# Context tiles ahead of latent tiles in the first layer's attention

## The chip, the cores and the metric

The kernel runs on one core of a Trainium2 chip, as one program that the host launches once. The metric is the device time of one execution in microseconds (us). Engines are named as in the profile: PE is TensorE (products and transposes, into PSUM), PEld its weight loads, DVE is VectorE, ACT is ScalarE, POOL is GpSimd, SP is SyncE, which here only issues loads. Each engine runs its own instructions in order and waits on semaphores.

## The reference, cut to what matters

A two-layer backbone works on 512 latent tokens and 256 context tokens of width 1024. Each layer modulates and normalises the tokens, projects them into four head groups (neighbourhood attention, a convolution, grouped-query attention, differential attention), joins these by one output projection, and then runs an expert-choice feed-forward network of 16 experts. The context stream is needed only as long as another layer follows:

```python
for l in range(DEPTH):
    need_ctx = l < DEPTH - 1
    sh1, sc1, g1, sh2, sc2, g2 = jnp.split((cond @ w_mod[l] + b_mod[l])[:, None, :], 6, axis=-1)
    ...
    y, yc = token_mixers(u, uc, w_in[l], ..., need_ctx)
    h = h + g1 * (y @ w_out[l])
    ...
    if need_ctx:
        hc = hc + g1c * (yc @ w_out[l])
```

So in the first layer the attention has latent and context queries, in the second latent ones alone. A latent query sees latent keys and all 256 context keys (the neighbourhood heads a window of the latent ones, with a position bias); a context query sees the 256 context keys. The results of different query tiles do not depend on one another.

## The kernel before, in words

**Layers.** The program's layer index `l` is 0 and 1; the texts say layer 1 and layer 2. Everything is float32.

**Query tiles and pairs.** Queries are cut in tiles of 128: four latent tiles (`lat`), two context tiles (`ctx`, layer 1 alone). For each tile there are eight pairs in a fixed order, `A_PAIRS` = G, D, D, G, N, D, D, N (G grouped-query, D differential, N neighbourhood). A pair is two score matrices of 128 queries. Layer 1 has 48 pairs, numbered in the order in which they are worked, layer 2 has 32. A latent pair of kind G or D has 768 keys, of kind N 512 or 640, a context pair has 256.

**The stages of a pair.** PE makes the scores (L748) in PSUM banks 0 to 2 (context: 0 and 1). DVE copies them negated into one of eight buffers `ex` and finds the minimum (L1608; for latent N pairs L1603 and L1604, which add the bias table). PE may start the next pair's scores only when DVE has done both halves (`s_max`), but for two of the four latent products, which `s_half` lets through. ACT takes the exponential (L1236). DVE makes the factors (L1619 to L1628), POOL multiplies (L1838, after `s_rec`; it signals `p_norm`). PE transposes the weights in groups of up to four 128-blocks, called fills (L769), into banks 3 to 6; ACT or DVE copies each out to `pt` (L1245, L1635). PE multiplies with the values (L785) into bank 7, for two heads at a time: one of 36 value groups, or quads. ACT copies that out (L1251). A quad needs three fills for a latent tile (two for N pairs with 512 keys) and one for a context tile.

**The order on each engine** is written as lists of steps with a time in units of one pair, sorted. Scores of pair p stand at p - 0.57, fills 2.54 and value groups 4.8 behind their pair, evacuations of the outputs 7.61 behind. So work of up to some eight pairs is in flight.

**The modulation blocks.** `w_mod` is read in blocks of 2 MB. Blocks 8 to 12 ("late") are multiplied during layer 1's attention: products (L540), a copy out, a pick by a small product (L551), an addition on DVE (L1425). Blocks 8 to 11 stand at pairs 0 to 3 and use banks 5 and 6, which the third and fourth fill need too; the fifth, block 12, uses bank 2, which latent scores occupy, and stands at 34.8, in the context tiles.

**Loads.** SP issues the loads (L470) in one fixed order into ring slots; it waits for each slot until PE has released what was there (L520). The order around the attention is bias table, blocks 8 to 12, two blocks of the output projection, blocks 13, 14, 15 and so on. Block 11 takes block 8's slot, block 12 takes block 9's, block 13 takes block 12's, and block 14 takes the bias table's, which DVE frees after the last biased pair. Blocks 15 and 16 wait for the squares of the differential heads' norm, right behind the attention. POOL adds a mask to the bias table once (`bias_done`).

**What follows.** The last outputs are awaited, ACT squares the differential heads' outputs, and PE's next product (L802) opens their norm; then comes the output projection (L809).

Of the kernel before, what the change touches and what calls it, by code (L numbers as in the profile page):

```python
# [31 lines left out]
TL, TC = LAT // P, CTX // P  # L32
# [88 lines left out]
def program(nc, a, out):  # L121

    ctx = ExitStack()
    with ctx:
# [12 lines left out]
        mod = sb("mod", [P, LAYERS, 48, 2])  # L137
# [214 lines left out]
        A_PAIRS = (("G", 0), ("D", 0), ("D", 1), ("G", 1), ("N", 0), ("D", 2), ("D", 3), ("N", 1))  # L352
# [32 lines left out]
        for l in range(LAYERS):  # L385
            at_l = Attention()
            at_l.base = dict(totals)
            tiles = [("lat", t) for t in range(TL)] + [("ctx", t) for t in range(TC if l == 0 else 0)]
            at_l.pairs = [(kind, g, where, t) for where, t in tiles for kind, g in A_PAIRS]
            at_l.heads = [(p, i) for p, (kind, _, _, _) in enumerate(at_l.pairs) for i in range(1 if kind == "D" else 2)]  # L390
            at_l.quads = [(2 * q, at_l.pairs[at_l.heads[2 * q][0]][2:], QUAD_OUT[q % 6]) for q in range(len(at_l.heads) // 2)]
            at_l.fills, at_l.fills_of = [], []
            for q, (h0, _, _) in enumerate(at_l.quads):
                n = (2 * len(key_tiles(at_l.pairs[at_l.heads[h0][0]])) + 3) // 4
                at_l.fills_of.append(range(len(at_l.fills), len(at_l.fills) + n))
                at_l.fills += [(q, j, "DVE" if (j == 1 if n > 1 else q % 2) else "ACT") for j in range(n)]
            at_l.rec_of, n = {}, 0
            for p, (kind, _, _, _) in enumerate(at_l.pairs):
                for i in range(1 if kind == "D" else 2):
                    n += 1  # L400
                    at_l.rec_of[p, i] = n
            totals["own"] += sum(2 if x[0] == "D" or (x[0] == "N" and x[2] == "lat") else 0 for x in at_l.pairs)
            totals["pairs"] += len(at_l.pairs)
            totals["lat"] += 8 * TL
            totals["units"] += 2 * len(at_l.pairs)
            totals["recs"] += n
            totals["heads"] += len(at_l.heads)
            totals["fills"] += len(at_l.fills)
            totals["quads"] += len(at_l.quads)
            for owner, key in (("ACT", "by_act"), ("DVE", "by_dve")):  # L410
                totals[key] += sum(f[2] == owner for f in at_l.fills)
            A.append(at_l)
# [95 lines left out]
        def _(pe):  # L508
# [87 lines left out]
            for l in range(LAYERS):  # L596
# [126 lines left out]
                steps += [(fill_at(f) + 2.54, "turn", i) for i, f in enumerate(at_l.fills)]  # L723
                steps += [(pair_at(q) + 4.8, "values", q) for q in range(len(at_l.quads))]
                if l == 0:
                    steps += [(x - 0.45 - 0.07 * (x == 3), "mod", x) for x in range(4)] + [(34.8, "mod", 4)]
                    steps += [(x + 0.45 + 0.15 * (x == 3), "pick", x) for x in range(4)] + [(35.8, "pick", 4)]
                for _, what, i in sorted(steps):
                    if what == "scores":
                        kind, g, where, t = at_l.pairs[i]  # L730
# [12 lines left out]
                        for n, (x, k0, k1, c0) in enumerate(cuts):  # L743
                            r0, rn = rows[x]
                            if n == 3:

                                pe.wait_ge(s["s_half"], s0["lat"] + i + 1)
                            mm = pe.matmul(psf[:, c0:c0 + k1 - k0], qk[r0:r0 + rn, qt, q0:q0 + P], qk[r0:r0 + rn, kt, k0:k1],  # L748
                                           start=True, stop=True, tile_position=(r0, 0))
                            if n == 0 and where == "lat":  # L750
                                mm.then_inc(s["s_half"], 1)
# [634 lines left out]
        def _(dve):  # L1386
# [75 lines left out]
            for l in range(LAYERS):  # L1462
# [116 lines left out]
                    steps += [(p + 2.31, "inverse", (p, 0))] if kind == "D" else [(p + 1.43 + 0.01 * i, "inverse", (p, i)) for i in range(2)]  # L1579
                steps += [(fill_at(f) + 4.76, "turned", i) for i, f in enumerate(at_l.fills) if f[2] == "DVE"]  # L1580
                if l == 0:
                    steps += [(x + 2.07, "pick", x) for x in range(4)] + [(36.1, "mod", 4), (37.1, "pick", 4)]
                for _, what, i in sorted(steps, key=lambda x: x[0]):
                    if what == "top":
                        p, x = i // 2, i % 2
# [10 lines left out]
                                hd = at_l.heads.index((before // 2, before % 2))  # L1596
                                dve.wait_ge(s["t_mm"], s0["fills"] + turned_last(at_l, hd) + 1)
                        if kind == "N" and where == "lat":
                            if p < 8:
                                dve.wait_ge(sig["bias_done", l], since("bias_done", l) + 1)  # L1600
                            off, kn = NA_TABLE[t], NA_KEYS[t][1]
                            src, ctx_src = (psf[:, 2 * LAT * x:2 * LAT * x + kn], psf[:, LAT + CTX * x:LAT + CTX * x + CTX])
                            own(dve.tensor_scalar(dst[:, kn:kn + CTX], ctx_src, -1.0, 3.0e38, ALU.mult, ALU.min, accum_out=low))  # L1603
                            dve.tensor_tensor_reduce(dst[:, 0:kn], src, bt[:, 2 * g + x, off:off + kn], -1.0, low,  # L1604
                                                     ALU.add, ALU.min, low).then_inc(s["s_max"], 1)
                        else:
                            kn = TOK if where == "lat" else CTX
                            dve.tensor_scalar(dst[:, 0:kn], src, -1.0, 3.0e38, ALU.mult, ALU.min,  # L1608
                                              accum_out=low).then_inc(s["s_max"], 1)
# [411 lines left out]
```

## Time and profile before

| what | value |
|---|---|
| median of three runs | 2106.33 us |
| lowest and highest | 2102.73 and 2106.6 us |
| the profiled execution's own time | 2109.61 us |
| its span, first to last instruction | 2107.8 us |
| mean granted PE clock | 0.968 |
| busy: PE, DVE, ACT, POOL | 1944.1, 675.9, 508.3, 344.5 us |

The profile is of one execution. Its rows give times from the start of the span. Busy time is the union of an engine's instructions; matmuls are pipelined, so a busy PE is not at its peak. A row of the timeline merges instructions of one kind that follow each other; in brackets stand the idle time before it and what ended it. The granted clock is a share of 2.4 GHz; 0.50 is 1.2 GHz.

### The profile page before, as it was taken

How to read it: one execution, taken by the hardware profiler on the slowest of the kernel's cores; microseconds unless marked ns; L12 is line 12 of the kernel's file. 1: busy time of each engine (PE TensorE's matmuls, PEld its weight loads, DVE VectorE, ACT ScalarE, POOL GpSimd, SP SyncE). 2: the span in 40 equal slices, each digit the busy share in tenths (PEclk: the TensorE clock that was granted, in tenths of full speed). 3: DMA queues.
4: the chain of work that ended last, by engine and by line, in shares of the span. 5: the costliest groups of instructions: out<-in, count | busy, mean ns of one | idle time of the engine just before them, and what ended most of it. 6: DMA issues, size and time to landing. Idle time of an engine off the chain costs nothing.

```text
span 2107.8 us, 40919 instructions
## 1 busy us (share of the span) xinstructions
PE 1944.1 (92%) x18270; PEld 1262.0 (60%) x18270; DVE 675.9 (32%) x1327; ACT 508.3 (24%) x1124; POOL 344.5 (16%) x200
## 2 busy tenths in 40 slices
PE   6999999989879999999999999989894999998897
PEld 4656667655546666766665755557642666655554
DVE  3085368762520000000002325268735011111112
ACT  4001246650402111211111311236612111110112
POOL 0004037740000111001110005037700000000000
PEclk9999999999989999999999799989997999999998
DMA  9431140041499999999996312110046899999995
GB/s 402 168 146 40 40 200 1 2 160 40 185 385 420 404 400 410 406 410 399 395 388 271 136 49 75 40 41 1 1 160 252 340 427 427 427 427 426 426 428 216
DMA packets 44779, 525.48 MB, mean 249 GB/s; under 512 B 5248, under 2 KB 6272, under 8 KB 14528
## 3 DMA queue, kind: packets, MB, share of 16 engines
q1 hardware_dynamic: 36176, 492.21, 56.5%
q0 software_dynamic: 6992, 25.43, 3.8%
q10 hardware_dynamic: 1440, 5.24, 0.6%
q8 instruction: 145, 2.38, 0.4%
q14 instruction: 26, 0.21, 0.0%
HBM read 506.88 MB, written 15.99 MB: 248 GB/s over the span
## 4 chain that ended last, share of the span: by engine, by line
PE 70%; DMA 11%; DVE 6%; issue 5%; PEld 3%; POOL 2%; ACT 2%; ACTq 0%; SPq 0%; DVEq 0%; PEldq 0%; POOLq 0%
PE ps L943 14%; PE ps L626 12%; PE ps L937 9%; PE ps L949 7%; PE ps L809 7%; PE ps L644 4%; DMA arena<-in_w_exp 4%; PE ps L748 4%; PE ps L1004 2%; PE ps L769 2%; POOL arena L1838 2%; DMA u<-in_w_exp 2%; PE ps L785 2%; DMA ring<-in_w_exp 2%; DVE arena L1608 1%
## 5 line engine op out<-in xcount | busy, mean ns | idle before, releaser
L626 PE MATMUL ps<-u,ring 128*128 128x512 f32 (+1 forms) x800 | 276.9, 507 | 0.0
L1838 POOL TENSOR_SCALAR arena<-arena,rsum 128x768 f32<-128x768 f32 (+3 forms) x120 | 216.6, 1821 | 284.1 <-DVE rsum L1628 237.5
L626 PEld LDWEIGHTS ps<-u,ring 128*128 128x128 f32 x800 | 151.7, 190 | 123.7 <-issue 115.7
L1757 DVE SCALAR_TENSOR_TENSOR arena<-arena,ps 128x512 f32<-128x512 f32 x40 | 27.4, 685 | 539.5 <-ACT arena L1312 539.5
L943 PE MATMUL ps<-ring,arena 128*32 128x256 f32 x3200 | 184.9, 383 | 6.1 <-PE ps L949 4.1
L937 PE MATMUL ps<-ring,arena 128*64 128x256 f32 x1376 | 156.3, 382 | 10.2 <-DMA ring<-in_w_exp 6.4
L937 PE MATMUL ps<-arena 128*64 128x256 f32 x1344 | 151.7, 380 | 11.9 <-ACT arena L1320 6.5
L943 PEld LDWEIGHTS ps<-ring,arena 128*32 128x32 f32 x3200 | 115.8, 111 | 66.9 <-issue 14.2
L1236 ACT ACTIVATE arena<-arena,negmax 128x768 f32<-128x768 f32 (+3 forms) x160 | 129.9, 812 | 102.8 <-DVE arena L1608 81.4
L937 PEld LDWEIGHTS ps<-ring,arena 128*64 128x64 f32 x1376 | 102.2, 138 | 60.9 <-DMA ring<-in_w_exp 11.6
L809 PE MATMUL ps<-u,ring 128*128 128x512 f32 (+1 forms) x384 | 137.8, 521 | 0.0
L949 PE MATMUL ps<-ring,arena 128*32 128x256 f32 x1600 | 135.5, 380 | 0.0
L937 PEld LDWEIGHTS ps<-arena 128*64 128x64 f32 x1344 | 99.3, 137 | 60.1 <-DMA arena<-in_w_exp 10.2
L748 PE MATMUL ps<-arena 64*128 64x256 f32 (+4 forms) x576 | 113.3, 499 | 22.5 <-DVE arena L1608 11.1
L943 PE MATMUL ps<-arena 128*32 128x256 f32 x2304 | 131.7, 379 | 0.5 <-PE ps L949 0.5
L1312 ACT ACTIVATE arena<-ps 128x512 f32<-128x512 f32 x40 | 23.9, 599 | 437.5 <-PE ps L937 221.5
L949 PE MATMUL ps<-arena 128*32 128x256 f32 x1152 | 128.2, 381 | 0.0
L1608 DVE TENSOR_SCALAR_CACHE_REDUCE arena<-ps 128x768 f32<-128x768 f32 (+1 forms) x128 | 100.4, 822 | 64.5 <-PE ps L748 63.4
L644 PE MATMUL ps<-ring,u 128*128 128x256 f32 (+1 forms) x576 | 113.2, 354 | 5.6 <-ACT u L1135 3.8
L644 PEld LDWEIGHTS ps<-ring,u 128*128 128x128 f32 x576 | 97.1, 196 | 24.6 <-issue 8.6
L809 PEld LDWEIGHTS ps<-u,ring 128*128 128x128 f32 x384 | 73.0, 190 | 64.5 <-issue 61.2
L943 PEld LDWEIGHTS ps<-arena 128*32 128x32 f32 x2304 | 84.8, 110 | 38.2 <-issue 0.9
(214 smaller groups left out, 2310.1 us busy)
## 6 DMA issues: line engine op xcount, KB each, us to landing
ring<-in_w_exp SPq DMA_DIRECT2D x93, 2048.0 KB, 25.3
arena<-in_w_exp SPq DMA_DIRECT2D x78, 2048.0 KB, 31.6
ring<-in_w_mod SPq DMA_DIRECT2D x20, 2048.0 KB, 8.2
u<-in_w_exp SPq DMA_DIRECT2D x20, 2048.0 KB
ring<-in_w_in SPq DMA_DIRECT2D x10, 2048.0 KB, 13.4
ring<-in_w_out SPq DMA_DIRECT2D x4, 2048.0 KB, 8.9
arena<-in_w_mod SPq DMA_DIRECT2D x4, 2048.0 KB
u_rows<-arena ACTq DMA_DIRECT2D x10, 512.0 KB, 3.2
```

Of the source, the lines that this page charges most:

```text
L626: mm = pe.matmul(ps[:, bb, 0:n], w[:, k, P * ct:P * ct + P], u[:, k, t0:t0 + n], start=k == 0, stop=k == KD - 1)
L644: mm = pe.matmul(ps[:, 4 + nv % 2, 0:cn], u[:, k, P * t:P * t + P], w[:, k, c0:c0 + cn], start=k == 0, stop=k == KD - 1)
L748: mm = pe.matmul(psf[:, c0:c0 + k1 - k0], qk[r0:r0 + rn, qt, q0:q0 + P], qk[r0:r0 + rn, kt, k0:k1], start=True, stop=True, tile_position=( ...
L769: mm = pe.transpose(ps[:, 3 + i % 4, P * x:P * x + P], ex[:, (2 * p + e) % N_EX, P * (y % n):P * (y % n) + P], cst("ident"))
L785: mm = pe.matmul(ps[64 * e:64 * e + 64, 7, 0:P], val[:, kt, v0:v0 + HD], pt[:, i % N_PT, c0:c0 + P], start=x == 0, stop=x == len(ktiles) - ...
L809: mm = pe.matmul(ps[:, 4 + 2 * (i % 2) + c, 0:n], w[:, k, P * (i % 4):P * (i % 4) + P], u[:, k, t0:t0 + n], start=k == 0, stop=k == KD - 1)
L937: mm = pe.matmul(ps[64 * c:64 * c + 64, bank, cols:cols + 256], stationary(k, i), cut(w[i], k, c), start=k == 0, stop=k == KD - 1)
L943: mm = pe.matmul(ps[g:g + 32, bank, cols:cols + 256], stationary(k, i)[:, 32 * r:32 * r + 32], cut(w[i], k, c), start=k == 0, stop=k == KD ...
L949: mm = pe.matmul(ps[g:g + 32, bank, cols:cols + 256], stationary(k, 2 + e), cut(w[e], k, c), start=k == 0, stop=k == KD - 1, tile_position ...
L1236: act.activation(ex[:, i % N_EX, 0:kn], ex[:, i % N_EX, 0:kn], ACT.Exp, scale=-1.0, bias=negmax[:, i % 16:i % 16 + 1], accum_out=sums[:, i ...
L1608: dve.tensor_scalar(dst[:, 0:kn], src, -1.0, 3.0e38, ALU.mult, ALU.min, accum_out=low).then_inc(s["s_max"], 1)
L1838: pool.tensor_scalar(e0, e0, rsum[:, c0:c0 + 1], None, ALU.mult).then_inc(s["p_norm"], 1)
```

## The change

In layer 1 the two context tiles now come first, pairs 0 to 15, and the four latent tiles follow as pairs 16 to 47. Layer 2 has no context tiles and keeps its order. `at_l.first` is the number of pairs ahead of the first latent one, by which the count of `s_half` is corrected, and the wait for `bias_done` is tied to the first latent tile. Block 12 keeps its place in the context tiles: its steps go from 34.8 to 5.5 on PE, from 36.1 to 6.8 on DVE, its picks likewise. Blocks 8 to 11 stay at pairs 0 to 3, which are context pairs now. The order of SP's loads is the same list.

```diff
--- before.py
+++ after.py
@@ -385,7 +385,8 @@
         for l in range(LAYERS):
             at_l = Attention()
             at_l.base = dict(totals)
-            tiles = [("lat", t) for t in range(TL)] + [("ctx", t) for t in range(TC if l == 0 else 0)]
+            tiles = [("ctx", t) for t in range(TC if l == 0 else 0)] + [("lat", t) for t in range(TL)]
+            at_l.first = len(A_PAIRS) * (len(tiles) - TL)
             at_l.pairs = [(kind, g, where, t) for where, t in tiles for kind, g in A_PAIRS]
             at_l.heads = [(p, i) for p, (kind, _, _, _) in enumerate(at_l.pairs) for i in range(1 if kind == "D" else 2)]
             at_l.quads = [(2 * q, at_l.pairs[at_l.heads[2 * q][0]][2:], QUAD_OUT[q % 6]) for q in range(len(at_l.heads) // 2)]
@@ -723,8 +724,8 @@
                 steps += [(fill_at(f) + 2.54, "turn", i) for i, f in enumerate(at_l.fills)]
                 steps += [(pair_at(q) + 4.8, "values", q) for q in range(len(at_l.quads))]
                 if l == 0:
-                    steps += [(x - 0.45 - 0.07 * (x == 3), "mod", x) for x in range(4)] + [(34.8, "mod", 4)]
-                    steps += [(x + 0.45 + 0.15 * (x == 3), "pick", x) for x in range(4)] + [(35.8, "pick", 4)]
+                    steps += [(x - 0.45 - 0.07 * (x == 3), "mod", x) for x in range(4)] + [(5.5, "mod", 4)]
+                    steps += [(x + 0.45 + 0.15 * (x == 3), "pick", x) for x in range(4)] + [(6.5, "pick", 4)]
                 for _, what, i in sorted(steps):
                     if what == "scores":
                         kind, g, where, t = at_l.pairs[i]
@@ -744,7 +745,7 @@
                             r0, rn = rows[x]
                             if n == 3:
 
-                                pe.wait_ge(s["s_half"], s0["lat"] + i + 1)
+                                pe.wait_ge(s["s_half"], s0["lat"] + i - at_l.first + 1)
                             mm = pe.matmul(psf[:, c0:c0 + k1 - k0], qk[r0:r0 + rn, qt, q0:q0 + P], qk[r0:r0 + rn, kt, k0:k1],
                                            start=True, stop=True, tile_position=(r0, 0))
                             if n == 0 and where == "lat":
@@ -1579,7 +1580,7 @@
                     steps += [(p + 2.31, "inverse", (p, 0))] if kind == "D" else [(p + 1.43 + 0.01 * i, "inverse", (p, i)) for i in range(2)]
                 steps += [(fill_at(f) + 4.76, "turned", i) for i, f in enumerate(at_l.fills) if f[2] == "DVE"]
                 if l == 0:
-                    steps += [(x + 2.07, "pick", x) for x in range(4)] + [(36.1, "mod", 4), (37.1, "pick", 4)]
+                    steps += [(x + 2.07, "pick", x) for x in range(4)] + [(6.8, "mod", 4), (7.8, "pick", 4)]
                 for _, what, i in sorted(steps, key=lambda x: x[0]):
                     if what == "top":
                         p, x = i // 2, i % 2
@@ -1596,7 +1597,7 @@
                                 hd = at_l.heads.index((before // 2, before % 2))
                                 dve.wait_ge(s["t_mm"], s0["fills"] + turned_last(at_l, hd) + 1)
                         if kind == "N" and where == "lat":
-                            if p < 8:
+                            if t == 0:
                                 dve.wait_ge(sig["bias_done", l], since("bias_done", l) + 1)
                             off, kn = NA_TABLE[t], NA_KEYS[t][1]
                             src, ctx_src = (psf[:, 2 * LAT * x:2 * LAT * x + kn], psf[:, LAT + CTX * x:LAT + CTX * x + CTX])
```

## Rows read from the trace of the kernel before

**Rows 1.** The page: engine, busy us, share of the span, instructions.

```profile
PE 1944.1 (92%) x18270; PEld 1262.0 (60%) x18270; DVE 675.9 (32%) x1327; ACT 508.3 (24%) x1124; POOL 344.5 (16%) x200
```

**Rows 2.** Windows: stretch, length, busy us per engine (groups), clock, DMA share, GB/s.

```profile
352.20:383.80 31.60, 29.48 (x270) 22.69 (x270) 24.68 (x67) 21.77 (x51) 24.99 (x12) 1.00 0.01 2
436.40:450.40 14.00, 11.43 (x96) 6.78 (x96) 10.18 (x48) 9.92 (x38) 10.15 (x12) 1.00 0.28 120
450.40:459.40 9.00, 5.03 (x48) 3.28 (x48) 3.70 (x14) 4.66 (x16) 3.65 (x4) 1.00 0.01 2
303.70:307.00 3.30, 1.83 (x14) 1.52 (x14) 2.26 (x12) 2.60 (x6) 3.30 (x2) 1.00 0.99 422
307.10:313.90 6.80, 6.80 (x40) 4.95 (x39) 2.45 (x5) 3.26 (x7) 4.00 (x3) 0.50 0.54 231
1394.10:1428.40 34.30, 25.45 (x158) 18.16 (x158) 21.10 (x59) 17.83 (x39) 18.45 (x9) 0.80 0.11 46
```

**Rows 3.** Timeline of PE, layer 1's latent tiles: start, length, line, form [idle before].

```profile
285.04 1.56 PE L748 MATMUL ps<-arena 64*128 64x256 f32 x8 [2.38 <-DVE arena L1553]
286.53 1.93 PE L540 MATMUL ps<-ring,cond_w 128*32 128x256 f32 x32
...
290.15 0.61 PE L551 MATMUL ps<-const,arena 128*128 128x4 f32 x4
290.69 1.93 PE L540 MATMUL ps<-ring,cond_w 128*32 128x256 f32 x32
...
298.48 1.93 PE L540 MATMUL ps<-ring,cond_w 128*32 128x256 f32 x32
...
305.25 1.09 PE L769 MATMUL ps<-const,arena 128*128 128x128 f32 x8 [1.47 <-DVE mod L1425]
306.27 2.18 PE L748 MATMUL ps<-arena 32*128 32x256 f32 x8
...
320.90 1.56 PE L748 MATMUL ps<-arena 64*128 64x256 f32 x8 [0.90 <-DVE negmax L1604]
```

**Rows 4.** Timeline of PE, later in layer 1's attention and just behind it.

```profile
352.23 1.56 PE L748 MATMUL ps<-arena 64*128 64x256 f32 x8 [0.95 <-DVE negmax L1604]
...
411.71 1.45 PE L748 MATMUL ps<-arena 64*128 64x256 f32 x8
...
434.76 0.70 PE L748 MATMUL ps<-arena 64*128 64x256 f32 x4
...
436.35 0.70 PE L748 MATMUL ps<-arena 64*128 64x256 f32 x4 [0.29 <-DVE arena L1608]
...
450.44 0.70 PE L748 MATMUL ps<-arena 64*128 64x256 f32 x4
...
459.46 2.82 PE L802 MATMUL ps<-arena,const 128*128 128x512 f32 x8 [1.33 <-ACT arena L1256]
```

**Rows 5.** Timeline of PE, layer 2's attention: pairs 0, 1, 8 and 31, and what follows.

```profile
1394.14 1.56 PE L748 MATMUL ps<-arena 64*128 64x256 f32 x8 [2.27 <-DVE arena L1553]
1397.75 1.56 PE L748 MATMUL ps<-arena 32*128 32x256 f32 x8 [2.05 <-DVE arena L1608]
...
1428.39 1.56 PE L748 MATMUL ps<-arena 64*128 64x256 f32 x8 [0.90 <-DVE negmax L1604]
...
1519.20 1.45 PE L748 MATMUL ps<-arena 64*128 64x256 f32 x8
...
1534.44 1.96 PE L802 MATMUL ps<-arena,const 128*128 128x512 f32 x4 [1.12 <-ACT arena L1256]
```

**Rows 6.** DMA issues at 289.49 and 428.99 us: count, KB, us to landing.

```profile
ring<-in_w_mod SPq DMA_DIRECT2D x1, 2048.0 KB, 8.5
...
ring<-in_w_mod SPq DMA_DIRECT2D x1, 2048.0 KB, 7.4
```

**Rows 7.** Timeline of SyncE, from 428 us: two loads' issues.

```profile
428.99 0.80 SPq L470 DMA_DIRECT2D ring<-in_w_mod  x2
```

**Rows 8.** Timeline of POOL: the mask added to the bias table.

```profile
158.23 26.26 POOL L1829 TENSOR_TENSOR ring<-ring,const 128x896 f32<-128x896 f32 x4 [107.75 <-DMA ring<-in_rpb]
```

## The prediction

> **What bounds the kernel now.** I read the page first: TensorE is busy 92% of the span, the next compute engine 32%, so nothing but PE and what PE waits for can set the end [rows 1]. The change touches one stage, the attention of the first layer, so what counts is which wait ends last there. Second view, PE's timeline: from the first scores at 285.04 us to the first product after the attention at 459.46 us the stage takes 174.42 us [rows 3, 4]. Third view, the stage cut into stretches. One latent tile in the middle costs 31.6 us with PE busy 29.5, so 2 us of it are waits; seven context pairs take 14.0 us with PE busy 11.4; the last 9.0 us are drain, PE busy 5.0 [rows 2].
>
> Back to the timeline, for the step from pair to pair. It is a loop: scores, VectorE's negated copy with its minimum, and only then the next scores, because the scores have one PSUM buffer. Bare, as layer 2 shows it before anything else is in flight, it is 3.61 us for a latent pair [rows 5], and 1.59 us for a context pair (434.76 to 436.35) [rows 4]. In full flow a latent step averages 3.92 us, a context step 2.01 us (14.09 us for seven). A group's row lasts 0.07 us longer than the distance to the next start (1.56 against 286.53 - 285.04), so latent scores hold PE 1.49 us, context scores 0.63, a pick 0.54, a modulation block 1.86 [rows 3, 4]. A latent step with block and pick is then 1.49 + 0.54 + 1.86 = 3.89 us: beside a loop of 3.61 the blocks fit almost wholly into time in which PE would have waited for VectorE.
>
> The early part of the stage holds two losses. PE waits 1.47 us for the addition of modulation block 10 before it may transpose into that bank. And after 3.3 us in which PE is busy only 1.83 us, with a pick, transposes and scores that use 32 rows, the granted clock falls to 0.50, the 1.2 GHz level, for 6.8 us, all of them busy: the scores there take 2.18 us [rows 2, 3]. Work that takes twice as long for 6.8 us costs at most 3.4 us; I take 3.1, since part of each group is not clocked so.
>
> [...]
>
> **The change part by part.** The work is the same: 48 pairs, 96 exponentials, 72 scalings on GpSimd, 36 value groups, five blocks. No instruction is added or removed. The latent pattern is shifted by 16 pairs, 32 score buffers, 12 fills and 12 value groups; eight `ex` buffers, four fill banks, two `pt` halves and six outputs divide these, so latent pairs meet the same buffers as before. What moves is who is in flight with whom, priced as three stretches.
>
> *Latent, first to last pair.* Before: 285.04 to 411.71 us, 126.67 us. After, all four tiles run in a filled pipeline. The second tile takes 31.33 us (320.90 to 352.23), the third with the fourth to its last pair 59.48 us [rows 3, 4]; layer 2's pairs 8 to 31 take 1519.20 - 1428.39 = 90.81 us, and so do those of layer 1, so the pattern repeats [rows 5]. For the first tile I take 31.33 less a gain: about five of its steps carry only context work beside the scores and can drop to the bare loop, 5 x (3.92 - 3.61) = 1.6 us: 29.7 us. Sum 29.7 + 31.33 + 59.48 = 120.5 us, 6.2 us less; this is where the two losses (4.6 us) go. Bounds: 119.7 us (all eight steps at the loop) and 122.1 us (no gain).
>
> *The drain.* Before, 450.44 to 459.46 us, 9.0 us. After, it is a latent drain, which layer 2 has: 1519.20 to 1534.44 us, 15.24 us [rows 5]. The squares at its end are 768 wide here instead of 512, which I put at 0.2 us by the idle time ahead of the last row (1.33 against 1.12 us) [rows 4, 5]. So 15.4 us, 6.4 us more. Bounds 15.2 and 16 us.
>
> *Context.* Before: 411.71 to 450.44 us, 38.73 us for the step into the context tiles and 15 steps in them, latent work in flight included. After, 16 steps from an empty pipeline. Pair 0 to 1 is scores and block 8: 2.5 us. The loop no longer hides the blocks, being 1.6 us long and not 3.6: pairs 1 to 3 are 0.63 + 0.54 + 1.86 = 3.03 us each, 6.1 us. Next comes block 11, and it is late: its load can start only when block 8 is done. Before, block 8 ended at 288.46 us, the load was issued at 289.49 and took 8.5 us to land, at 298.0, just ahead of its use at 298.48 [rows 3, 6]. After, block 8 ends at 287.5 us, the issue is at about 288.3 (0.8 later, my choice: fewer scores stand before the release), the landing at 296.7. PE is ready at 285.04 + 2.5 + 6.1 + 0.63 + 0.54 = 294.8 us and waits 1.9 us. Pair 3 to 4: 0.63 + 0.54 + 1.9 + 1.86 + 0.6 (a fill) = 5.5 us. Pairs 4 to 8: four steps at 2.01; block 12 and its pick, 2.40 us less the idle time of two steps, 2 x 2.57/7 [rows 2], 1.7 us; block 11's pick 0.5; less 0.8 for a pipeline not yet full, by judgement: 9.4 us. Pairs 8 to 16: 16.1 us. Sum 2.5 + 6.1 + 5.5 + 9.4 + 16.1 = 39.6 us, 0.9 us more. Block 12's load is issued near 291.4 us and queues behind block 11's; it lands by 301.7, 5.0 us after it at the 422 GB/s of the stretch from 303.7 us [rows 2], and PE needs it near 303: no wait. Bounds: 36.8 us, if block 11 takes the 7.4 us of block 13 [rows 6] from 287.5 us (wait 0.1) and pairs 4 to 8 run 1.0 us nearer the loop; 42.7 us, if the clock falls once for as long as before (3.1 us).
>
> The Trainium skill, "DMA: Bandwidth & Descriptors", gives about 2.0 us fixed per transfer and some 436 GB/s. By an estimate from that page block 11 would land after 6.8 us, the wait would be 0.3 us and the sum 1.6 us smaller; the trace's 7.4 and 8.5 us stand against it.
>
> *Moved with it, at no price.* The table that the biased latent pairs need is masked by 184.5 us, 100 us ahead of either order [rows 8]. SyncE's queue: block 13 waits for block 12's slot and goes out near 306 us instead of 428.99; block 14 waits for the bias table's slot, freed by the last biased pair, near 447 us instead of right behind block 13 [rows 7]. Behind it stand blocks 15 and 16, but they wait for the squares just before 459 us anyway; 13 and 14 are used after the output projection, 80 us later. With that cover gone, one load of 7.4 us would show. Block 12's wait for its predecessors' additions is met two pairs earlier. The wait that held PE 1.47 us has more slack in steps, because a context group needs one fill, not three.
>
> *Sum.* 39.6 + 120.5 + 15.4 = 175.5 us against 174.4 us: +1.1 us. The first product after the attention moves from 459.46 to 460.5 us, and what follows moves with it. The profiled execution took 2109.61 us (span 2107.8 us, 1.8 us around it), 3.3 us above the median; I apply the difference to the median 2106.33: 2107.4 us. 0.2% is 4.2 us, about what a measurement of this kernel can tell from no change.
>
> **The rivals.** (a) *Faster*: the context fill runs near its loop and block 11 lands in time. Lower bounds together: 36.8 + 119.7 + 15.2 = 171.7 us, -2.7 us: 2103.6 us. It passes 4.2 us only if the later context pairs run 0.2 us under their present step as well, over eight steps. For it: 4.6 us of known loss go. Against: the drain grows by 6.4 us whatever the fill does. 0.12.
>
> (b) *Slower*, by the clock in the context fill. Short scores, transposes and the wait for block 11 stand there, like what preceded the fall at 307 us; in layer 2, where PE starts on latent scores alone, the clock averages 0.80 over 34.3 us [rows 2, 3]. A fall as long as before's 6.8 us costs 3.1 us: +4.2 us, 2110.5 us. That is the point from which it decides. Against: modulation products, on all rows, stand on both sides of the wait, and in the context tiles before the clock is 1.00 from 436 to 459 us, drain included [rows 2]. That it falls, 0.25; that it passes 4.2 us, 0.14.
>
> (c) *Slower by the queue*: block 14's later load delays 15 and 16. It would have to be 12 us later than worked out; then 7.4 us, 2114.8 us. 0.02.
>
> (d) *Block 11 not waited for*: its wait is smaller because PE comes later than I think. Then 1.9 us less, 2105.5 us. 0.07.
>
> **How the numbers follow.** Likeliest: no change with the wait seen, 0.65, at 2107.4 us; with (d) within 0.2%: 0.72. Faster by more: (a), 0.12. Slower by more: (b) and (c), 0.16. Range 2102.5 to 2111.5 us. The lower end is 2103.6 less 1.1 us, for the scatter of three runs 3.9 us apart. All upper bounds (42.7 + 122.1 + 16) give +6.4 us, which needs the fall and every mishap; I cut at the fall with 1.0 us of the first tile's gain missing.
>
> **What would show it.** The fall at 307 us and the wait before the third fill are gone; PE waits about 2 us for `ring<-in_w_mod` near 295 us; latent scores start near 324.6 us, the last near 445.1; the drain is 15.4 us; blocks 15 and 16 go out near 460 us. The prediction is wrong if the clock is low anywhere from 290 to 330 us, if the latent pairs start before 321 or after 328 us, or if the drain is not latent-long.

## The result, and the profile after

| kernel | median | range | runs |
|---|---|---|---|
| before | 2106.18 us | 2098.89 to 2112.51 | 20 |
| after | 2109.56 us | 2101.15 to 2114.79 | 20 |

The ratio is 1.002, 95% interval 1.0010 to 1.0029: slower by 3.4 us, clear of zero. That is within the 4.2 us that the prediction calls no change and inside its range, though the interval (2.1 to 6.1 us) reaches past 4.2. The profiled execution took 2111.69 us with a span of 2109.9 us, 2.1 us more than before's. A second profile of each kernel, below, shows that this agreement was partly luck.

The page hardly differs; PE is as busy as in [rows 1]:

```profile
PE 1942.3 (92%) x18270; PEld 1259.6 (60%) x18270; DVE 676.0 (32%) x1327; ACT 508.2 (24%) x1124; POOL 344.4 (16%) x200
```

Windows of the changed kernel by stage, columns as in [rows 2]: context pairs 0 to 7, 8 to 15, the first latent tile, the other three, the drain; then two stretches with a low clock.

```profile
285.00:308.40 23.40, 22.24 (x244) 12.59 (x244) 10.73 (x55) 11.48 (x37) 8.28 (x9) 0.93 0.94 389
308.40:324.10 15.70, 12.76 (x104) 7.55 (x104) 11.77 (x56) 11.13 (x42) 10.65 (x12) 1.00 0.44 188
324.10:355.40 31.30, 27.31 (x198) 19.97 (x198) 23.19 (x66) 19.30 (x48) 21.44 (x13) 0.89 0.00 1
355.40:446.20 90.80, 85.05 (x778) 65.32 (x778) 70.09 (x188) 62.33 (x144) 71.55 (x35) 1.00 0.01 2
446.20:461.60 15.40, 10.44 (x118) 8.27 (x116) 6.72 (x18) 7.17 (x18) 7.49 (x4) 1.00 0.36 136
286.20:289.60 3.40, 3.40 (x32) 1.39 (x22) 0.59 (x5) 1.40 (x5) 0.93 (x1) 0.50 0.68 289
334.00:340.80 6.80, 6.16 (x22) 4.63 (x24) 5.61 (x14) 3.87 (x10) 2.20 (x1) 0.50 0.00 0
```

PE's timeline of the changed kernel, at the points that answer to [rows 3, 4]:

```profile
284.99 0.70 PE L749 MATMUL ps<-arena 64*128 64x256 f32 x4 [2.37 <-DVE arena L1554]
285.62 3.13 PE L541 MATMUL ps<-ring,cond_w 128*32 128x256 f32 x32
288.68 1.14 PE L749 MATMUL ps<-arena 32*128 32x256 f32 x4
...
296.52 1.93 PE L541 MATMUL ps<-ring,cond_w 128*32 128x256 f32 x32
...
324.13 1.56 PE L749 MATMUL ps<-arena 64*128 64x256 f32 x8 [0.29 <-DVE arena L1609]
...
327.64 1.56 PE L749 MATMUL ps<-arena 32*128 32x256 f32 x8 [0.77 <-DVE arena L1609]
...
334.64 2.93 PE L749 MATMUL ps<-arena 64*128 64x256 f32 x8 [1.36 <-DVE arena L1609]
...
355.36 1.56 PE L749 MATMUL ps<-arena 64*128 64x256 f32 x8 [0.90 <-DVE negmax L1605]
...
446.19 1.45 PE L749 MATMUL ps<-arena 64*128 64x256 f32 x8
...
461.64 2.82 PE L803 MATMUL ps<-arena,const 128*128 128x512 f32 x8 [1.33 <-ACT arena L1257]
```

The stage runs from 284.99 to 461.64 us, 176.65 us against 174.42 in the kernel before. Read from the starts of scores (L749), its parts are: context pairs 284.99 to 324.13, 39.14 us (predicted 39.6); latent pairs 324.13 to 446.19, 122.06 us (predicted 120.5); drain 15.45 us (predicted 15.4). The starts 355.36 and 446.19 are 90.83 us apart, within 0.02 us of the 90.81 us that the same pairs take before [rows 3 to 5]. Two stretches of 1.2 GHz stand where there were none before, at 286.2 us for 3.4 us (block 8 takes 3.13 us instead of 1.93) and at 334.0 us for 6.8 us (pair 19's scores take 2.93 us instead of 1.56); the one at 307 us is gone. SyncE's timeline, for [rows 7]: block 13 is issued at 306.32, block 14 by 449.9 (the row merges both), blocks 15 and 16 at 461.53 us, 0.11 us ahead of the stage's end. In the kernel before they go out at 459.34 us, 0.12 us ahead of it, so block 14's later place in the queue does not delay them.

```profile
288.88 3.82 SPq L471 DMA_DIRECT2D ring<-in_w_mod  x2
...
306.32 143.60 SPq L471 DMA_DIRECT2D ring<-in_w_mod  x2
461.53 0.80 SPq L471 DMA_DIRECT2D arena<-in_w_mod  x2
```

### The profile page after: what moved, and what is told of

Its sections match the earlier page's. It is cut to its first block, busy times and chain, and to the rows that moved or that the text cites. A ratio compares the mean times of both kernels' runs of the same rounds, so it can differ in the third digit from the quotient of the medians.

```text
span 2109.9 us, 40923 instructions
## 1 busy us (share of the span) xinstructions
PE 1942.3 (92%) x18270; PEld 1259.6 (60%) x18270; DVE 676.0 (32%) x1327; ACT 508.2 (24%) x1124; POOL 344.4 (16%) x200
## 4 chain that ended last, share of the span: by engine, by line
PE 70%; DMA 11%; DVE 6%; issue 5%; PEld 3%; POOL 2%; ACT 2%; ACTq 0%; SPq 0%; DVEq 0%; PEldq 0%; POOLq 0%
PE ps L944 14%; PE ps L627 12%; PE ps L938 9%; PE ps L950 7%; PE ps L810 7%; PE ps L645 4%; DMA arena<-in_w_exp 4%; PE ps L749 4%; DMA ring<-in_w_exp 3%; PE ps L1005 2%; POOL arena L1839 2%; PE ps L770 2%; PE ps L786 2%; DVE arena L1609 1%; DMA ring<-in_w_mod 1%
## 5 line engine op out<-in xcount | busy, mean ns | idle before, releaser
L938 PEld LDWEIGHTS ps<-ring,arena 128*64 128x64 f32 x1376 | 102.4, 138 | 62.6 <-DMA ring<-in_w_exp 13.5
L749 PE MATMUL ps<-arena 64*128 64x256 f32 (+4 forms) x576 | 114.5, 503 | 25.3 <-DVE arena L1609 14.9
```

The costliest lines, as they stand in the source:

```text
L938: mm = pe.matmul(ps[64 * c:64 * c + 64, bank, cols:cols + 256], stationary(k, i), cut(w[i], k, c), start=k == 0, stop=k == KD - 1)
```

## The experiments

"Stage" is always first scores to first product behind the attention, in us. Ten kernels ran, each with one profile, the two main ones with a second. The table gives the time to pair 8, the stage, and where in the stage the clock was at 1.2 GHz (start and length; such a stretch is called a fall). The last column compares the whole time with that of the kernel before. In it the unaltered kernel before comes out at 1.0011 against itself, so a difference of 0.1% between kernels means nothing there; the stages in the profiles tell more.

| kernel | pair 8 after | stage | low clock in the stage | ratio of times, 95% interval |
|---|---|---|---|---|
| before | 35.86 | 174.42 | 307.1, 6.8 us | |
| before, again | 32.71 | 171.29 | none | 1.0011 (0.9996 to 1.0026) |
| after | 23.46 | 176.65 | 286.2, 3.4; 334.0, 6.8 us | 1.0020 (1.0010 to 1.0029) |
| after, again | 22.32 | 174.35 | none | 1.0010 (0.9994 to 1.0027) |
| context, latent, context | 23.29 | 174.26 | 285.8, 3.4 us | 1.0013 (1.0000 to 1.0026) |
| latent, context, latent | 34.08 | 177.98 | 285.0, 366.9, 452.2, 3.4 us each | 1.0024 (1.0007 to 1.0041) |
| after, products added | 22.29 | 181.25 | 308.8, 10.2 us | 1.0031 (1.0016 to 1.0046) |
| after, block 12 in the drain | 20.75 | 172.78 | 285.6, 3.4 us | 0.9986 (0.9972 to 1.0000) |
| before, block 12 in the drain | 32.71 | 169.29 | none (one of 3.4 us just behind it, 454.2) | 1.0000 (0.9984 to 1.0015) |
| before, products added | 34.21 | 172.79 | 286.0, 3.4 us | 0.9994 (0.9976 to 1.0013) |
| before, both edits | 33.63 | 170.37 | 286.1, 3.4 us | 1.0000 (0.9984 to 1.0016) |
| context ends, block 12 last | 20.62 | 171.58 | 286.6, 3.4 us (another just behind the stage, 457.3) | 0.9994 (0.9976 to 1.0012) |

The first profile of each unaltered kernel is the one of the result; the second is an experiment.

**After, again.** No edit.

> The changed kernel unaltered, to see which parts of its profile repeat. The stage is counted from the first scores of layer 1's attention to the first product behind it (176.65 us in the first look, 174.42 us in the kernel before). Theory A (the schedule sets the stage, clock falls come on top): outside stretches with a low clock every start repeats within 0.1 us; the low stretch of 6.8 us in the first latent tile comes back, since it follows latent scores with short context work between; the low stretch at the stage's first product may stay away. Stage 174.9 to 176.7 us. Theory B (the difference is scatter between executions): the stage of the second look differs by more than 2 us in places where the clock is 1.00. Ratio to the kernel before: A 1.001 to 1.002, B 1.000.

Windows of this profile: context pairs 0 to 7, 8 to 15, the first latent tile, the drain; the last one covers the place of the fall at 334 us:

```profile
286.60:309.00 22.40, 20.64 (x246) 12.11 (x246) 10.69 (x55) 11.61 (x37) 8.26 (x9) 1.00 1.00 413
309.00:324.70 15.70, 12.78 (x106) 7.58 (x106) 11.76 (x55) 11.12 (x42) 10.70 (x12) 1.00 0.42 179
324.70:354.70 30.00, 24.35 (x196) 17.89 (x196) 23.02 (x65) 19.16 (x48) 21.34 (x13) 1.00 0.00 1
445.60:461.00 15.40, 10.40 (x119) 8.26 (x117) 6.68 (x18) 7.17 (x18) 7.48 (x4) 1.00 0.37 136
333.00:340.00 7.00, 4.93 (x39) 3.73 (x36) 6.58 (x15) 3.94 (x9) 2.21 (x1) 1.00 0.00 0
```

Theory A was right on the repeats (steps outside low stretches agree within 0.1 us, but for the one that waits for block 11; the drain is 15.45 us again) and wrong on the fall: it did not come back, and the stage is a little under the 174.9 to 176.7 us expected. The first latent tile takes 30.05 us without it, 31.23 us with it. So that fall of 6.8 us cost 1.2 us and not 3: at the full clock PE is busy 4.93 of the 7 us at that place and waits for the rest. The early fall cost 1.1 us (23.46 against 22.32). Without any fall the stage of the changed kernel is 174.35 us.

PE's timeline of this profile shows block 11's wait, and the first latent scores of pairs 19 to 21. Block 11's load went out at 289.37 us, and PE's wait for it ended 7.7 us later:

```profile
287.28 1.93 PE L541 MATMUL ps<-ring,cond_w 128*32 128x256 f32 x32
...
295.85 0.61 PE L552 MATMUL ps<-const,arena 128*128 128x4 f32 x4
297.05 1.93 PE L541 MATMUL ps<-ring,cond_w 128*32 128x256 f32 x32 [0.59 <-DMA ring<-in_w_mod]
...
303.60 1.93 PE L541 MATMUL ps<-ring,cond_w 128*32 128x256 f32 x32
...
335.18 1.56 PE L749 MATMUL ps<-arena 64*128 64x256 f32 x8 [1.36 <-DVE arena L1609]
...
338.91 1.45 PE L749 MATMUL ps<-arena 64*128 64x256 f32 x8 [0.71 <-DVE arena L1609]
...
342.68 0.63 PE L770 MATMUL ps<-const,arena 128*128 128x128 f32 x4 [1.15 <-POOL arena L1839]
343.24 1.56 PE L749 MATMUL ps<-arena 32*128 32x256 f32 x8
```

PE waits 0.59 us, where 1.9 was predicted; block 12 needs no wait, as predicted.

**Before, again.** No edit.

> The kernel before unaltered, for a second look at its stage. Theory D (the clock fall at 307 us belongs to the execution and not to the kernel; it cost 3.15 us, 35.86 against the 32.71 us that the first eight pairs took with block 12 moved and the clock at 1.00): the fall is absent or elsewhere, a stage without any fall is 171.3 us, and every start outside a fall repeats within 0.1 us. Then the change costs 174.35 - 171.3 = 3.1 us with no fall on either side. Rival (the fall is a fixed part of this order): it comes again after the wait of 1.47 us, and the stage is 174.4 us. Ratio to itself 1.000.

```profile
286.60:319.40 32.80, 30.15 (x301) 21.31 (x301) 21.49 (x63) 19.53 (x43) 18.45 (x9) 1.00 0.74 303
413.60:449.00 35.40, 30.76 (x298) 19.67 (x298) 23.86 (x107) 22.86 (x80) 23.40 (x23) 1.00 0.31 120
449.00:458.00 9.00, 5.02 (x49) 3.29 (x49) 3.64 (x13) 4.65 (x16) 3.64 (x4) 1.00 0.01 2
305.00:312.00 7.00, 5.53 (x52) 4.36 (x52) 5.04 (x17) 4.07 (x9) 7.00 (x5) 1.00 1.00 426
```

```profile
298.09 1.56 PE L748 MATMUL ps<-arena 64*128 64x256 f32 x8
...
300.12 1.93 PE L540 MATMUL ps<-ring,cond_w 128*32 128x256 f32 x32
301.98 1.53 PE L769 MATMUL ps<-const,arena 128*128 128x128 f32 x12
303.44 1.45 PE L748 MATMUL ps<-arena 64*128 64x256 f32 x8
...
306.90 1.09 PE L769 MATMUL ps<-const,arena 128*128 128x128 f32 x8 [1.47 <-DVE mod L1425]
307.92 1.56 PE L748 MATMUL ps<-arena 32*128 32x256 f32 x8
...
310.00 1.53 PE L785 MATMUL ps<-arena 128*64 128x128 f32 x24
...
319.40 1.56 PE L748 MATMUL ps<-arena 64*128 64x256 f32 x8 [0.90 <-DVE negmax L1604]
```

Above, windows (the first tile, the context tiles, the drain, and the place of the fall in [rows 2]) and PE's timeline of this profile. Theory D held: the wait of 1.47 us is there as in [rows 3], the scores behind it take 1.56 us and the values 1.53, the clock is 1.00, and pair 8 comes at 32.71 us. The stage without a fall is 171.29 us (457.97 - 286.68). The fall at 307 us belonged to one execution. The change costs 174.35 - 171.29 = 3.06 us between the two profiles that have no fall.

The two profiles also show, step by step, what a latent tile at the start gains when the blocks leave it. Blocks 9 and 10 stand in steps of 3.89 us each, against 3.51 without them. The step from pair 3 to pair 4, which holds a pick, block 11 and the first three fills, takes 5.35 us (298.09 to 303.44), all of it busy, against 3.73 (335.18 to 338.91). The step with the wait of 1.47 us takes 4.48 us (303.44 to 307.92), against 4.33 (338.91 to 343.24), the same as in every later latent tile: the wait is gone there, and one of 1.15 us for GpSimd's multiplication stands in its place. So of the 2.66 us that the tile gains, 2.4 lie in the three steps with blocks 9 to 11 and 0.15 in the step with the wait.

**Context, latent, context; and latent, context, latent.** These cross the two kernels' starts and ends. The cuts show the order alone; the counts of `s_half` follow it, and in the second block 12 stays with its context tiles, at 13.5.

```diff
-tiles = [("ctx", t) for t in range(TC if l == 0 else 0)] + [("lat", t) for t in range(TL)]
+tiles = [("ctx", 0)] * (l == 0) + [("lat", t) for t in range(TL)] + [("ctx", 1)] * (l == 0)
```

```diff
-tiles = [("ctx", t) for t in range(TC if l == 0 else 0)] + [("lat", t) for t in range(TL)]
+tiles = [("lat", 0)] + [("ctx", t) for t in range(TC if l == 0 else 0)] + [("lat", t) for t in range(1, TL)]
```

> One context tile first, the four latent tiles, the other context tile last. Theory A (start and end are priced separately and add up): the start costs 23.4 us for its eight pairs as in the changed kernel, four latent tiles 125.4 us with the clock fall or 122.4 us without, the last context tile 18.1 us to its last scores, the context drain 9.0 us: stage 173 to 176 us, no gain of note over the kernel before (174.4 us), because the 6.4 us that the drain gives back are spent on the context tile that now runs behind latent work. Theory B (the latent drain is what the change costs): the stage is the changed kernel's 176.65 less 6.4 us, 170.3 us, and the ratio to the kernel before is 0.998.

> One latent tile first, then both context tiles, then three latent tiles: the start of the kernel before and the drain of the changed one. Theory A: 35.9 us for the first eight pairs, 21.3 and 16.1 us for the context tiles, 28.2 to 31.2 us for the first latent tile behind them, 31.6 and 27.9 us, and 15.45 us of drain: stage 176.4 to 179.4 us, slower than both. Theory B (the drain alone counts): the stage is that of the changed kernel, 176.7 us. Rival C (blocks 8 to 11 in context pairs are what costs): the blocks are back in latent pairs, so the stage falls below the kernel before, to 173 us.

Windows of the first of them: context pairs 0 to 7, the drain.

```profile
284.60:307.90 23.30, 22.18 (x246) 12.61 (x246) 10.80 (x55) 11.53 (x37) 8.26 (x9) 0.93 0.95 391
449.80:458.80 9.00, 5.04 (x48) 3.28 (x49) 3.67 (x14) 4.65 (x16) 3.64 (x4) 1.00 0.00 0
```

The drain is 9.0 us as in the kernel before, and still the stage is 174.26 us and not 170.3: theory B fell. With its early fall taken off (0.97 us, 23.29 against 22.32) it is 173.3 us, 1.1 us under the changed kernel, not 6.4. The rest of the drain's gain goes back into the last context tile. Here the step into that tile takes 3.4 us, its seven further steps behind latent work 17.7 and the drain 9.0, 30.1 us in all; in the changed kernel the same tile (pairs 8 to 15) with the step out of it takes 15.7 and the drain 15.45, 31.1 us. The other cross is the slowest order of the four, 177.98 us, within theory A's 176.4 to 179.4. Its three falls make 2.4 us of that, by the same steps in other profiles (an estimate), and 175.5 us is still the slowest. Its blocks 8 to 11 stand in latent pairs and it gains nothing on the whole, so rival C fell as a sole cause. How much those blocks cost in the changed order, no run tests by itself.

**After, products added.** One product of 128 x 128 x 512 ahead of every fill and value group between pairs 16 and 20:

```diff
+def warm(bank, l=l, when=when):
+    if l == 0 and 16 < when < 20.5:
+        pe.matmul(ps[:, bank, :], qk[:, 6, 0:P], qk[:, 6, 0:LAT], start=True, stop=True)
```

> The changed kernel with one more product of 128 rows by 512 columns ahead of each fill and each value group between pairs 16 and 20; it goes to a bank that is overwritten at once and adds nothing to the output. Theory A (the clock falls in the first latent tile because PE has only latent scores, transposes and short values there): with the products in the idle time of the loop the clock stays at 1.00 in that tile, the tile takes 28.5 to 29.5 us instead of 31.2, and the stage shrinks by 2 to 3 us. Rival: the fall does not depend on what PE does there; then it comes all the same and the stage grows by 1 to 4 us, the added products' own time.

```profile
308.40:326.60 18.20, 16.98 (x104) 9.91 (x104) 11.85 (x56) 11.23 (x42) 10.64 (x12) 0.72 0.37 156
326.60:361.10 34.50, 32.52 (x214) 20.98 (x214) 23.05 (x66) 19.22 (x48) 21.39 (x13) 1.00 0.00 1
308.80:319.00 10.20, 10.08 (x52) 5.85 (x48) 5.79 (x27) 4.95 (x19) 5.44 (x6) 0.50 0.63 266
```

Windows: context pairs 8 to 15, first latent tile, the low stretch. The clock stayed at 1.00 in the first latent tile, as theory A expected, but it does so in the second profile without the products too, so this tells nothing of the cause. The rest was a miss. The products were not hidden: the tile takes 34.50 us against 30.05, and the stage is 4.6 us longer than the 176.65 us of after, more than the rival's 1 to 4 us. And the clock fell elsewhere, in context pairs 8 to 15 for 10.2 us, with the very work during which it was 1.00 in both profiles of the changed kernel; those pairs took 18.19 us instead of 15.69, 2.5 us. That is rival (b) of the prediction, met in one execution of a kernel whose work up to there is that of the changed one.

**Before, products added.** Two such products behind the fourth pick:

```diff
 mod_pick(MOD_LATE[i], late_bank(i), MOD_TOK["context"][i % 2])
+for _ in range(2 if i == 3 else 0):
+    pe.matmul(ps[:, 7, :], qk[:, 6, 0:P], qk[:, 6, 0:LAT], start=True, stop=True)
```

> The kernel before with two more products of 128 rows by 512 columns behind the fourth pick, where PE waits 1.47 us; they go to the values' bank, which is unused there, and add nothing to the output. Theory A (the fall at 307 us comes from what PE did just before it): the clock stays at 1.00, the stage is 2.5 to 3 us shorter, 171.5 to 172 us. Rival: the fall comes all the same, and the stage is 174.4 to 175 us.

No fall at 307 us, but there is none in the second profile of the unaltered kernel either: inconclusive. The stage, 172.79 us, holds an early fall. What it shows is that the products cost almost nothing in the 1.47 us wait: pair 8 at 34.21 us with an early fall, against 34.08 us in the order latent, context, latent, which has an early fall and no products.

**Block 12 in the drain.** Its products go behind the last scores, in the changed kernel (47.2 instead of 5.5; with a wait for the last minima, as it uses bank 2) and in the kernel before:

```diff
-[(34.8, "mod", 4)] ... [(35.8, "pick", 4)] ... [(36.1, "mod", 4), (37.1, "pick", 4)]
+[(46.8, "mod", 4)] ... [(48.0, "pick", 4)] ... [(48.9, "mod", 4), (49.6, "pick", 4)]
```

> The changed kernel with block 12 moved out of the context tiles into the latent drain: its products stand behind the last scores, ahead of the value group that waits 2.0 us for ScalarE. Theory A (a block in a context pair is exposed, because the loop there is 1.6 us): the context fill shrinks by 1.7 to 2.4 us (pair 16 starts near 322.2 us instead of 324.13), the drain grows by 0 to 1 us, the stage is 1 to 2 us shorter. Rival (the block was hidden in the context fill as well): pair 16 stays within 0.3 us, and the stage is as long or up to 1 us longer.

> The same for the kernel before: block 12 goes from pairs 34 to 36 into the context drain, where PE is idle for 1.3 us. Theory A: 1.5 to 2 us saved in the context tiles, 0.5 to 1 us given back in the drain, stage 173 to 173.5 us. Rival (hidden already): no change, 174.4 us. The clock fall in the first tile comes back, since nothing near it is altered.

PE's timeline of the kernel before with this edit, in the drain: block 12 (L540) fills the gap in front of the value groups, and the last product comes 9.0 us after the last scores, as ever.

```profile
445.95 1.93 PE L540 MATMUL ps<-ring,cond_w 128*32 128x256 f32 x32
447.81 0.66 PE L785 MATMUL ps<-arena 128*64 128x128 f32 x8
...
453.75 3.29 PE L802 MATMUL ps<-arena,const 128*128 128x512 f32 x5 [1.33 <-ACT arena L1256]
```

Theory A held in both, but for two things: the drain, which was to give back up to 1 us, gives back nothing, and the fall at 307 us, which was to come back in the kernel before, did not. That is what called for a second profile of it. In the kernel before the move saves 171.29 - 169.29 = 2.0 us between profiles without falls, all in the context tiles (from the first to the last context scores 33.37 us, was 35.35). In the changed kernel pair 8 comes 2.71 us sooner (20.75 against 23.46, both with the early fall) and the drain stays 15.45 us. So a block and its pick, 2.40 us of PE work, cost 2.7 us in a young context pipeline and 2.0 in an old one.

**Before, both edits.** Besides block 12, VectorE's addition of block 11 stands ahead of pair 4's minima:

```diff
-steps += [(x + 2.07, "pick", x) for x in range(4)]
+steps += [(x + 2.07 - 0.025 * (x == 3), "pick", x) for x in range(4)]
```

> The kernel before with block 12 in the context drain, and with VectorE adding block 11 ahead of pair 4's minima instead of behind them. The wait of 1.47 us before the third fill shrinks to about 0.1 us, but the minima start 0.6 us later, and the next scores wait for them. If the wait lay on the path, the first eight pairs take 31.3 us (1.4 less than 32.71); if the loop through VectorE's minima is what sets the next scores, 32.3 us (0.4 less). I expect the second: stage 168.9 us without a fall, 2.4 us under the kernel before without one, ratio 0.9988.

```profile
305.40 1.09 PE L769 MATMUL ps<-const,arena 128*128 128x128 f32 x8 [0.26 <-DVE mod L1425]
307.19 1.56 PE L748 MATMUL ps<-arena 32*128 32x256 f32 x8 [0.70 <-DVE negmax L1604]
```

On PE's timeline the wait for the addition is 0.26 us instead of 1.47, and behind it stands a new one of 0.70 us for the minima. Pair 8 comes at 33.63 us with an early fall, some 0.45 us under the 34.08 us of the other latent start with one, as expected if the loop sets the next scores. But this is less than the wait's own price, since the edit also starts pair 4's minima 0.66 us later (2.15 against 1.49 us behind the start of their scores). In the second profile of before VectorE has the minima done at 306.76 us, and pair 5's scores start at 307.92, because the 8 transposes that had waited go first:

```profile
306.68 0.08 DVE L1604 DVE_READ_ACCUMULATOR2_ANT negmax<- 128x1 f32 x1
306.68 0.16 DVE L1425 TENSOR_TENSOR mod<-ps,small 128x8 f32<-128x8 f32 x1
```

So of the 1.47 us some 1.0 us, those transposes' time, lay bare, by an estimate from these rows; the rest was under the loop. Without the early fall (1.37 us, 34.08 against 32.71) the stage would be 169.0 us, against 168.9 expected.

**Context ends, block 12 last.** The order context, latent, context with block 12 in the last tile's drain, steps as in the diff of block 12.

> One context tile first and one last, with block 12 in the last one's drain. If block 12 costs 2.7 us in a young context pipeline, as its move out of it showed, the first eight pairs take 20.6 us with the early clock fall or 19.5 us without, and the stage is 171.5 or 170.4 us, against 174.26 us with block 12 in the first tile (early fall there). Rival (its price depends on the falls and not on its place): 174 us. Either way it stays above the kernel before with block 12 moved (169.3 us), because the blocks 8 to 11 still stand in short context pairs.

Pair 8 at 20.62 us and a stage of 171.58 us, as expected with the early fall (20.6 and 171.5). It stays above the kernel before with the same edit, 169.29 us without a fall.

No version clearly beats the kernel before in measured time. The best stage without a fall is 2.0 us shorter, 0.1% of the whole, and its ratio is 1.0000 with an interval of 0.15% to either side. The lowest ratio, 0.9986 (0.9972 to 1.0000), belongs to the changed kernel with block 12 in the drain, whose stage is longer than before's 171.29 us; the ratios do not follow the stages at this size.

## Why the prediction was right, and what in it was wrong

**The forecast** (no change, 2107.4 us, range to 2111.5) held. The size was +1.1 us forecast, +3.4 us measured over 20 runs each, +3.06 us between profiles without falls.

**The drain**, 6.4 us more: right, 15.45 against 9.02 us, in both profiles of each kernel.

**The context stretch**, 39.6 us: without a fall it is 38.01 us, 0.7 us less than before and not 0.9 more. Pairs 0 to 3 were right to 0.1 us (2.50, 3.03, 3.03). Block 11's wait was mis-sized, 1.9 against 0.59 us: the load went out 2.7 us after the first scores, 0.5 sooner than was chosen, and took 7.7 us instead of 8.4. Pairs 4 to 8 took 9.48 us (9.4), pairs 8 to 16 15.69 us (16.1).

**The latent stretch**: this is the step that was wrong. After it takes 158.89 - 38.01 = 120.88 us without a fall, near the 120.5 predicted (first tile 30.05, not 29.7). But the 126.67 us set against it held 3.15 us that were not the kernel's. "This is where the two losses (4.6 us) go" counted the fall at 307 us as something that the old order causes and the change removes. Its own stretch is 123.54 us without the fall, the gain 2.66 us and not 6.2. The other loss, the 1.47 us wait, does go, but its step becomes only 0.15 us shorter, as the wait for GpSimd takes its place. (It is a wait for block 11's addition ahead of the fourth fill, not for block 10's ahead of the third: moving block 11's addition is what shortened it.) What the tile does gain comes from the blocks. The prediction read them as fitting "almost wholly" into PE's waiting time. Blocks 9 and 10 cost 0.4 us each; block 11, whose step also holds the first three fills, costs 1.6 us.

**Rebuilt**, without falls: context -0.7, latent -2.7, drain +6.4, in all +3.06 us. Two errors of opposite sign partly cancelled: the context stretch was put 1.6 us too long and the latent gain 3.5 us too large. The first pair of profiles differs by 2.2 us, because the falls in after (2.3 us) nearly made up for the one in before (3.15 us). So the close number was in part luck.

**The rivals.** (a) did not come. (b) came at its full size in one profile (10.2 us low, 2.5 us lost) of an altered kernel; after itself had a short fall at the start of the context fill (3.4 us low, 1.1 us lost), and its second profile had none. (c) did not: blocks 15 and 16 go out when the squares are done. (d) was half true: the wait shrank to 0.6 us, because the load was early and not because PE was late. What rival (b) took as a sign, the short work ahead of the fall at 307 us, decides nothing by itself: the same instructions stood there in both profiles of the kernel before, and the clock fell in one.

**Open**: what decides in an execution whether the clock falls at a place. Falls of 3.4 to 10.2 us stand at six places of this stage; at four of them the same work also ran without one, and the one at the stage's start came in seven of the twelve profiles. The products added against them showed nothing. Also open is how the 3.4 us of the medians divide over the 1650 us behind the stage. Equal kernels differ there by several us, and the traces show with what. From the stage's end to layer 2's first scores the kernel before takes 934.7 and 928.7 us in its two profiles, with the clock low for 58.0 and 41.0 us of it; after takes 935.5 and 931.2 us with 54.6 and 44.4 us. No shift between the two orders stands out of that. Windows of the two profiles of before at the place of the largest difference:

```profile
1174.00:1204.80 30.80, 28.37 (x101) 23.52 (x100) 10.58 (x21) 9.86 (x16) 0.00 (x0) 0.50 0.17 72
1172.70:1203.50 30.80, 28.37 (x129) 23.67 (x128) 12.68 (x27) 13.41 (x24) 2.48 (x3) 0.72 0.21 81
```

## What to carry to other kernels

A reordering conserves work, so price its two ends and each seam on their own: here a short-tile drain was worth 6.4 us, and a short-tile start gave back only half of it. Fixed side work (the weight blocks) is one reason, worked out and not tested: a long tile at the start took 2.66 us more with it, and the four short steps that took it over last 12.85 us where four bare ones would take 6.3. Look for idle time that nobody uses before changing an order: the drain took a whole block for nothing. And take a loss seen in one profile as the kernel's own only once a second profile of the unaltered kernel shows it.

## What the runs showed of the hardware

The granted clock of an unaltered kernel differs between executions by place: before has 6.8 and 0 us at 1.2 GHz in its stage, after 10.2 and 0 us, worth 3.15, 0, 2.3 and 0 us. What a fall costs depends on how much PE waits in it: 6.8 us cost 3.15 us where PE was always busy, and 1.2 us where PE was busy 6.16 us at half rate and would have waited at the full one. Outside such stretches the schedule repeats: 23 steps of latent pairs take 90.81 to 90.83 us in both layers of all four profiles of the two kernels.
